# Layer zero's input projections as seven half-size products, with the residual kept in DRAM meanwhile

## The edit

Each of the four projections of 1024 tokens x 512 columns is computed for pairs of token tiles (t and t + 4) as a 2 x 2 block product in the Winograd form of Strassen's method: seven products of 4 blocks of features and 256 columns in place of the equivalent of eight. The values' pair (1, 5) is left whole, as tile 5 was begun in the stage before. The gated queries and keys are formed the same way with 512 columns of tokens. VectorE makes the sums of tokens (`s1` to `s4`) and of weights, and adds the seven products up in SBUF; ScalarE copies the first product out of PSUM. The rotation then reads SBUF. The token sums lie where `g.x` lay, so the stage before stores `g.x` to `x_dram` tile by tile, and it is loaded back behind the projections. Both halves of the output weights are now loaded behind the last projection. The low-rank input is computed by four groups of 32 columns of the array, each summing two of the eight blocks, and the matmul after it, over 128 rows, adds up the four parts.

```diff
+            def put_away(t):
+                sp.wait_ge(xadded, 2 * t + 2)
+                sp.dma_start(g.x_dram[t * P:(t + 1) * P, :], g.x[:, t, :]).then_inc(g.x_sent, 16)
             for t in range(KEPT):
+                put_away(t)
...
+            for t in range(KEPT, NT):
+                put_away(t)
...
+    s1, s2, s3, s4 = (A.at(2048 * i, 4, 512) for i in range(4))
+    w_of = {"av": g.w_first, "aq": wb[0], "ak": wb[1], "bv": wb[0]}
+    c0_of = {"av": 1024, "aq": 0, "ak": 512, "bv": 2560}
+    sums_of = {z: [A.at(o, 4, 256) for o in (41728, 39424, 43008)] for z in ("av", "aq", "ak")}
+    sums_of["bv"] = [A.at(o, 4, 256) for o in (12288, 13312, 43008)]
...
+            def store_pair(block, n):
+                before = 0 if block == "av" else 6
+                for i in (1, 0):
+                    sp.wait_ge(v_made, before + 2 * n + 2 - i)
+                    to = z[tiles_of[block][n] + 4 * i]
+                    c0 = AV if block == "av" else BV
+                    sp.dma_start(to[:, c0:c0 + 512], acc_of[block][n % 2][i]).then_inc(v_out[n % 2], 16)
...
-            sp.wait_ge(mm, BVAL + 8)
-            sp.dma_start(wo[1], blocks_of(w_ab, 0, 512)(1)).then_inc(wo_in[1], 16)
+            store_pair("bv", 3)
+            sp.wait_ge(mm, END)
+            for n in range(2):
+                sp.dma_start(wo[n], blocks_of(w_ab, 0, 512)(n)).then_inc(wo_in[n], 16)
+            sp.dma_start(g.x, g.x_dram.rearrange("(t p) d -> p t d", p=P)).then_inc(x_home, 16)
...
+            def product(p, stationary, moving):
+                bank_free(p)
+                K, N = moving.shape[1], moving.shape[2]
                 for k in range(K):
+                    last = nc.tensor.matmul(g.ps[:, p % 6, 0:N], stationary[:, k, :], moving[:, k, :], start=(k == 0), stop=(k == K - 1))
+                last.then_inc(mm, 1)
+            def first_two(block, n):
+                t, wt = tiles_of[block][n], w_of[block]
+                product(base[block] + nth(n, 0), ht[:, 0:4, t * P:(t + 1) * P], wt[:, 0:4, 0:256])
+                product(base[block] + nth(n, 1), ht[:, 4:8, t * P:(t + 1) * P], wt[:, 4:8, 0:256])
+            def other_five(block, n, last_turns=None):
+                t, wt = tiles_of[block][n], w_of[block]
+                t1, t2, t4 = sums_of[block]
+                own, far = slice(t * P, (t + 1) * P), slice((t + 4) * P, (t + 5) * P)
+                pe.wait_ge(s_made, S_ORDER.index(t) + 1)
+                pe.wait_ge(t_made, 2 * sums_before[block] + 1)
+                product(base[block] + nth(n, 2), s2[:, :, own], t2)
+                product(base[block] + nth(n, 3), s3[:, :, own], wt[:, 0:4, 256:512])
+                product(base[block] + nth(n, 4), s1[:, :, own], t1)
+                if last_turns is not None:
+                    turn(last_turns)
+                pe.wait_ge(t_made, 2 * sums_before[block] + 2)
+                product(base[block] + nth(n, 5), ht[:, 4:8, far], t4)
+                product(base[block] + nth(n, 6), s4[:, :, own], wt[:, 4:8, 256:512])
+                if last_turns is not None:
+                    turn(last_turns + 1)
+            def feature_pair(n):
+                one, two = wb[1][:, :, n * P:(n + 1) * P], wb[1][:, :, 256 + n * P:256 + (n + 1) * P]
+                t1, t2, t4 = b_sums
+                p = BQK + 7 * n
+                product(p, one[:, 0:4, :], ht[:, 0:4, 0:512])
+                product(p + 1, one[:, 4:8, :], ht[:, 4:8, 0:512])
+                pe.wait_ge(s_made, 4)
+                pe.wait_ge(t_made, 2 * (sums_before["b"] + n) + 1)
+                product(p + 2, t2, s2)
+                product(p + 3, two[:, 0:4, :], s3)
+                product(p + 4, t1, s1)
+                pe.wait_ge(t_made, 2 * (sums_before["b"] + n) + 2)
+                product(p + 5, t4, ht[:, 4:8, 512:T])
+                product(p + 6, two[:, 4:8, :], s4)
...
+            product(0, ht[:, :, P:2 * P], g.w_first)
+            first_two("av", 0)
+            first_two("av", 1)
+            other_five("av", 0)
+            other_five("av", 1)
+            first_two("av", 2)
+            other_five("av", 2)
+            pe.wait_ge(consts, 16 * 11)
             for h in range(2):
-                group(BA + h, KD, lambda k: wba[:, k, :], lambda k: ht[:, k, h * 512:(h + 1) * 512], 16)
-            for i in range(8):
-                f, h = i // 2, i % 2
-                group(BQK + i, KD, lambda k: wb[1][:, k, f * P:(f + 1) * P], lambda k: ht[:, k, h * 512:(h + 1) * 512])
+                bank_free(BA + h)
+                for i in range(2):
+                    for j in range(4):
+                        last = nc.tensor.matmul(g.ps[32 * j:32 * j + 32, (BA + h) % 6, :], wba[:, 2 * j + i, :], ht[:, 2 * j + i, h * 512:(h + 1) * 512], start=(i == 0), stop=(i == 1))
+                last.then_inc(mm, 1)
+            pe.wait_ge(floated, 1)
+            nc.tensor.transpose(g.ps[:, 7, 0:NT], pos_r[0:NT, :], g.ident[0:NT, 0:NT]).then_inc(pos_tr, 1)
+            feature_pair(0)
+            feature_pair(1)
             pe.wait_ge(ba_taken, 2)
             for i in range(4):
                 f, h = i // 2, i % 2
-                group(DECAY + i, 1, lambda k: wa[0:16, f * P:(f + 1) * P], lambda k: bat[0:16, h * 512:(h + 1) * 512])
-            for s in range(24):
-                if s % 8 == 0:
-                    pe.wait_ge(w_in[s // 8 % 2], 16 * (s // 16 + 1))
-                tokens(ROT + s, s % 8, wb[s // 8 % 2])
-                if 2 <= s < 18:
-                    turn(s - 2)
-            pe.wait_ge(v_taken, 16)
+                bank_free(DECAY + i)
+                nc.tensor.matmul(g.ps[:, (DECAY + i) % 6, :], wa[:, f * P:(f + 1) * P], bat[:, h * 512:(h + 1) * 512], start=True, stop=True).then_inc(mm, 1)
+            for i, block in enumerate(("aq", "ak", "bv")):
+                pe.wait_ge(w_in[i % 2], 16 * (i // 2 + 1))
+                first_two(block, 0)
+                first_two(block, 1)
+                for n in range(4):
+                    if n >= 2:
+                        first_two(block, n)
+                    s = 8 * i + 2 * (n - 1)
+                    other_five(block, n, s if 0 <= s < 16 else None)
+            pe.wait_ge(taken, taken_before["bv"] + 24)
...
+            def token_sums(t):
+                own = slice(t * P, (t + 1) * P)
+                a11, a12, a21, a22 = ht[:, 0:4, own], ht[:, 4:8, own], ht[:, 0:4, (t + 4) * P:(t + 5) * P], ht[:, 4:8, (t + 4) * P:(t + 5) * P]
+                V.tensor_tensor(s1[:, :, own], a21, a22, ALU.add)
+                V.tensor_tensor(s3[:, :, own], a11, a21, ALU.subtract)
+                dve.drain()
+                V.tensor_tensor(s2[:, :, own], s1[:, :, own], a11, ALU.subtract)
+                dve.drain()
+                V.tensor_tensor(s4[:, :, own], a12, s2[:, :, own], ALU.subtract).then_inc(s_made, 1)
+            def weight_sums(one, two, sums, whole_read=0):
+                t1, t2, t4 = sums
+                V.tensor_tensor(t1, two[:, 0:4, :], one[:, 0:4, :], ALU.subtract)
+                dve.drain()
+                V.tensor_tensor(t2, two[:, 4:8, :], t1, ALU.subtract)
+                if whole_read:
+                    dve.drain()
+                    dve.wait_ge(mm, whole_read)
+                V.tensor_tensor(two[:, 0:4, :], two[:, 4:8, :], two[:, 0:4, :], ALU.subtract).then_inc(t_made, 1)
+                dve.drain()
+                V.tensor_tensor(t4, one[:, 4:8, :], t2, ALU.subtract).then_inc(t_made, 1)
...
+            def third_fourth(block, n):
+                low, high = acc_of[block][n % 2]
+                V.tensor_tensor(low[:, 256:512], p1[n % 2], arrived(base[block] + nth(n, 2))[:, 0:256], ALU.add).then_inc(taken, 1)
+                dve.drain()
+                V.tensor_tensor(high[:, 0:256], low[:, 256:512], arrived(base[block] + nth(n, 3))[:, 0:256], ALU.add).then_inc(taken, 1)
+            def fifth_sixth(block, n):
+                low, high = acc_of[block][n % 2]
+                dve.drain()
+                P5 = arrived(base[block] + nth(n, 4))[:, 0:256]
+                V.tensor_tensor(high[:, 256:512], high[:, 0:256], P5, ALU.add)
+                V.tensor_tensor(low[:, 256:512], low[:, 256:512], P5, ALU.add).then_inc(taken, 1)
+                dve.drain()
+                last = V.tensor_tensor(high[:, 0:256], high[:, 0:256], arrived(base[block] + nth(n, 5))[:, 0:256], ALU.add)
+                last.then_inc(taken, 1)
+                if block in ("av", "bv"):
+                    dve.drain().then_inc(v_made, 1)
+            def seventh(block, n):
+                low, high = acc_of[block][n % 2]
+                dve.drain()
+                V.tensor_tensor(low[:, 256:512], low[:, 256:512], arrived(base[block] + nth(n, 6))[:, 0:256], ALU.add).then_inc(taken, 1)
+                if block in ("av", "bv"):
+                    dve.drain().then_inc(v_made, 1)
...
+            dve.wait_ge(g.x_sent, 16 * NT)
+            token_sums(0)
+            token_sums(2)
+            weights_of("av")
```

(167 more changed lines are left out.)

274 lines of the change are left out of this document (129 added, 145 removed).

## What the kernel has to compute

```python
def rms_norm(x, g):
    return x * lax.rsqrt(jnp.mean(x * x, axis=-1, keepdims=True) + EPS) * g

def retnet_gla_mixer(h, positions, w_in, w_a2, b_a2, ret_g, gla_g, w_out):
    z = h @ w_in                      # (1024 x 1024) @ (1024 x 3600), float32
    aq, ak, av, ag, bq, bk, bv, bg, ba = split(z, widths 512,512,512,512,256,256,512,512,16)
    qa = rotary(heads(aq), positions)
    ka = rotary(heads(ak), positions) * (RET_DK ** -0.5)
    oa = retention_chunkwise(qa, ka, heads(av), log_gamma)
    oa = rms_norm(oa, ret_g) * jax.nn.silu(heads(ag))
    log_alpha = jax.nn.log_sigmoid(ba @ w_a2 + b_a2) / 16     # low-rank input of the decays: ba
    ob = gated_chunkwise(heads(bq) * (GLA_DK ** -0.5), heads(bk), heads(bv), heads(log_alpha))
    ob = rms_norm(ob, gla_g) * jax.nn.silu(heads(bg))
    return jnp.concatenate([oa, ob], axis=-1) @ w_out

# whole computation, x (1, 1024, 1024):
x = first_block(x, ...)                                # attention block; its result is the residual
x = x + retnet_gla_mixer(rms_norm(x, norm_mix_g[0]), ...)   # layer zero's mixer: the change
x = x + swiglu(rms_norm(x, norm_ffn_g[0]), ...)
x = x + hgrn2_mixer(...)
x = x + moe_swiglu(...)
return rms_norm(x, final_norm_g)
```

## The kernel as it stood

| what | value |
|---|---|
| median of three runs | 5452.41 us (5442.26 to 5453.4) |
| the profiled execution, its own time | 5446.74 us |
| the profiled execution, its span | 5444.9 us |
| TensorE matmuls busy | 5283.4 us, 97% of the span |
| VectorE busy | 1509.1 us, 28% |
| ScalarE busy | 1039.6 us, 19% |
| mean granted TensorE clock | 0.983 |
| layer zero's projections | about 765 to 1061 us of the span |

### One profiled run, no edit

The page is one execution under the profiler, slowest core; times in us unless marked ns, Lnnn a source line. Parts: engine busy times, 40 slices in busy tenths (PEclk is TensorE's granted clock), DMA queues, the critical chain, the costliest instruction groups (busy, mean ns, idle before and its releaser), DMA issues. The chain is left out here.

```text
span 5444.9 us, 53682 instructions
## 1 busy us (share of the span) xinstructions
PE 5283.4 (97%) x21071; PEld 3590.1 (66%) x21071; DVE 1509.1 (28%) x2702; ACT 1039.6 (19%) x1832; POOL 68.7 (1%) x92
## 2 busy tenths in 40 slices
PE   8989999999999999999997999999999999999996
PEld 4445544455444444445665888888888888889996
DVE  3334432345233333533664100000000010101113
ACT  3511212133100000431452111101010111111111
POOL 0000000000000000000000000000000000000002
PEclk9999999999999999999998999999999999999998
DMA  5153023311211133442121545454545555555657
GB/s 193 39 185 111 12 75 106 114 52 44 66 46 39 46 108 124 138 137 87 66 90 52 164 137 172 139 169 156 168 143 157 163 167 170 148 178 155 185 166 251
DMA packets 684972, 669.51 MB, mean 123 GB/s; under 512 B 17303, under 2 KB 607130, under 8 KB 682778
## 3 DMA queue, kind: packets, MB, share of 16 engines
q1 hardware_dynamic: 662312, 615.01, 36.0%
q0 software_dynamic: 9680, 35.66, 1.8%
q10 hardware_dynamic: 12834, 16.82, 0.9%
HBM read 564.67 MB, written 102.76 MB: 123 GB/s over the span
## 5 line engine op out<-in xcount | busy, mean ns | idle before, releaser
L3754 PE MATMUL psum<-arena 128*128 128x272 f32 (+4 forms) x7168 | 1568.5, 382 | 7.0 <-issue 4.0
L3754 PEld LDWEIGHTS psum<-arena 128*128 128x128 f32 x7168 | 1362.2, 190 | 212.0 <-issue 8.9
L3770 PE MATMUL psum<-arena 128*128 128x272 f32 (+4 forms) x3584 | 794.7, 382 | 9.5 <-DMA arena<-in_moe_w_down 7.3
L3770 PEld LDWEIGHTS psum<-arena 128*128 128x128 f32 x3584 | 677.7, 190 | 108.6 <-DMA arena<-in_moe_w_down 7.5
L3636 DVE TENSOR_TENSOR arena<-arena,psum 128x512 f32 x224 | 154.1, 688 | 1422.1 <-ACT arena L3696 1422.1
L1379 PE MATMUL psum<-arena 128*128 128x512 f32 x1120 | 480.8, 592 | 0.0
L1379 PEld LDWEIGHTS psum<-arena 128*128 128x128 f32 x1120 | 212.8, 190 | 267.9 <-issue 267.9
L1872 PE MATMUL psum<-arena 128*128 128x512 f32 (+2 forms) x664 | 292.2, 598 | 1.9 <-PEq L99 1.9
L3696 ACT ACT_TABLE_LOAD x112 | 143.7, 1283 | 766.6 <-PE psum L3754 766.6
L1429 PE MATMUL psum<-arena 128*128 128x512 f32 x616 | 265.0, 592 | 0.0
L3696 ACT ACTIVATE arena<-psum 128x512 f32<-128x512 f32 x224 | 133.7, 597 | 573.7 <-PE psum L3754 572.5
(11 more groups left out here) (495 smaller groups left out, 4581.9 us busy)
## 6 DMA issues: line engine op xcount, KB each, us to landing
arena<-in_moe_w_gate SPq DMA_DIRECT2D x112, 1024.0 KB, 5.0
arena<-in_moe_w_up SPq DMA_DIRECT2D x112, 1024.0 KB, 7.5
arena<-in_moe_w_down SPq DMA_DIRECT2D x64, 1792.0 KB, 8.4
y_dram<-zeros SPq DMA_DIRECT2D x1, 22528.0 KB
arena<-in_ab_w_in SPq DMA_DIRECT2D x7, 2048.0 KB, 8.1
z_dram<-arena SPq DMA_DIRECT2D x52, 256.0 KB, 2.2
arena<-z_dram SPq DMA_DIRECT2D x8, 1664.0 KB, 7.0
x_dram<-arena SPq DMA_DIRECT2D x24, 512.0 KB, 4.7
```

The source lines that it names most:

```text
L3754: last = nc.tensor.matmul(g.ps[:, 2 * f + a, 0:N], wup[b][:, k, a * 256 + f * P:a * 256 + (f + 1) * P], xt[:, k, 0:N], start=(k == 0), sto ...
L3770: last = nc.tensor.matmul(g.ps[:, 4 + b, 0:N], wdn[b][:, k, :], hid[:, k, 0:N], start=(k == 0), stop=(k == EF_T - 1))
```

## Forecast, written ahead of the run

TensorE was taken to set the time in the projections: about 40 us of records go, new waits cost 7 us, giving 5419 us from 5452, range 5405 to 5438, faster with chance 0.89.

## Measured

Faster: a run takes 0.68% less time than it did.

| | before | after |
|---|---|---|
| median of the timed runs | 5452.36 us (5442.26 to 5453.4, 4 runs) | 5410.45 us (5404.62 to 5415.48, 4 runs) |
| span of the profiled execution | 5444.9 us | 5413.3 us |
| TensorE busy | 5283.4 us | 5242.6 us |
| VectorE busy | 1509.1 us | 1595.9 us |
| first product of the stage | 765.0 us | 765.3 us |

The ratio after to before is 0.9932, with a 95% interval of 0.992 to 0.9944: the kernel became faster, by 42 us in the medians, and by 37 us (30.5 to 43.6) by the ratio. The forecast was 5419 us, range 5405 to 5438.

The account below looks back on a forecast made before the run.

Parts of the forecast that it names:

- 26 us for fifteen token pairs: Projections: 56 records of 256 columns replace 32 of 512, a pair falling from 13.7 to 12.0 us, 26 us in all.
- 7 us for the features: Features of the gated queries and keys: 16 records of 512 columns dropped, saving 7 us.
- its bound: Projections: narrow records cost slightly over half a wide one; 272-column groups at 0.219 us bound this at 840 x 0.004 = 3 us.
- The forecast of 10 us: Low-rank input: its 32 records cost 13.9 us; if four column groups run side by side, about 10 us go.
- VectorE's sums: Projections: sums and rotations take VectorE about 10 us a pair against TensorE's 13 us, so it keeps up.
- strongest way to no gain: Projections: VectorE's dependent adds hold PSUM banks and set each pair's pace, residual comes late, time 5458 us; no separate chance given.
- 7 us of new waits: TensorE waits at the stage's start, around decays and angles, and at the join to the chunk loop, 7 us together.
- about when they are first needed: Chunk loop: 8 MB of weights and residual, at 2 MB per 8.1 us, land some 35 us in, about when needed.

Follow-up runs that it names:

- the run with 192 columns: Changed kernel with token-pair products using 192 of their 256 columns, output differs; only the stretch was read: 217.6 us, 38.1 us shorter than the changed kernel.

## Review

### Why the prediction was right, and which term was off

**The cause of the gain is TensorE's own time in the projections of layer zero: matmul records that the changed kernel does not run, and about 1.7 us of higher clock.** From the first product of the stage to the first gate product of the chunk loop the kernel took 299.0 us before and 255.7 us after: 43.3 us less, where the matmul records sum to 43.8 us less. At the last output product of the loop the changed kernel was 41.9 us ahead, and the median moved by 42 us. With an eighth product computed again for every pair the same stretch grew by 32.8 us (32.6 by the sum of its records), for twelve pairs only by 20.7 (20.6), with two extra products by 65.6 (65.2). The eighth product and the low-rank input in one group of columns, each put back alone, lengthened the stretch by 32.8 and 10.7 us, together 43.5 us, where the whole change had shortened it by 43.3.

**Seven products in place of eight.** The forecast was 26 us for fifteen token pairs and 7 us for the features, less up to 3 us because records of 256 columns cost more than half of one of 512. Measured: 274.9 us became 241.4 us, 33.5 us. The penalty was smaller than its bound: in an even stretch 40 narrow records take 8.80 us, and less the last one's own 0.38 us that is (8.80 - 0.38)/39 = 0.2159 us from one to the next; 16 wide ones give (7.03 - 0.59)/15 = 0.4293 us. Twice 0.2159 is 0.4318, so 840 records lose 1 us. At these prices the records left out are worth 31.5 us; 1.7 of the other 2.0 us are the clock, told below.

The bound itself rested on a misread row. The forecast took the experts' matmuls of the kernel before, 1568.5 us for 7168 records, for records of 272 columns at 0.219 us. The row says "(+4 forms)": its mean mixes five widths, from 240 to 272 columns. Asked for by form, the same trace has both widths apart:

```profile
L3754 PE MATMUL psum<-arena 128*128 128x272 f32 x1792 | 412.6, 393 | 3.5 <-DMA arena<-in_moe_w_up 3.0 <-issue 0.5
L3754 PE MATMUL psum<-arena 128*128 128x256 f32 x1792 | 387.3, 379 | 1.1 <-issue 1.1
```

A record of 272 columns cost 412.6/1792 = 0.230 us there, so the bound would have been 13 us and not 3; a record of 256 columns cost 0.216 us, which is the price that the changed kernel paid. The small term came out nearly right because the mixed mean lay close to the right row.

**The low-rank input.** The forecast of 10 us was right: 32 records took 13.9 us before and 3.6 us after, a factor of 3.9 for four column groups, and with the eight blocks summed in one group again, and the decays over its 32 rows, the stretch grew by 10.7 us. The Trainium skill, on its page "TensorE: Matmul & The Clock Gate", in the section on packing small matmuls, says that matmuls in separate groups of 32 columns run at the same time, and gives a factor of 2.38 for three of them; here it agrees in kind, with 3.9 for four.

**A gain that the forecast did not have: the clock behind the decays.** Summing the low-rank input in four groups also made the matmul behind it, which gives the decays, run over 128 rows in place of 16. Before, eight records over 16 rows took 3.7 us, and from 888.0 to 891.4 us, right behind them, the granted clock was 0.50, the level of 1.2 GHz: 3.4 us at half speed, 1.7 us lost. In the changed kernel it was 1.00 from 787 to 1019 us, and so it was in the profiles of the four experiments that kept the 128 rows and all columns. With the low-rank input in one group the decays ran over 32 rows, from 870.0 to 873.7 us, and the clock was 0.50 from 873.7 to 877.0 us. The transfers are not the difference: the DMA engines were as busy in the changed kernel behind its decays (share 1.02) as in the other two (1.03). No run changed the rows alone, so that the few rows are the cause is likely and not shown.

**VectorE's sums.** The forecast was that they hide: about 10 us for a pair with its rotations against 13 of TensorE. VectorE was busy 63.0 us from 765 to 1064 us before and 148.0 us from 765 to 1021 us after, and TensorE did not wait for it beyond 1.2 us. While the last twelve pairs ran it was busy 7.8 us of 12.75 us a pair; from 866 to 966 us, where nearly every pair has rotations beside it, 67.7 of 100 us, some 8.6 us a pair. With four more operations of 512 columns a pair for VectorE the stretch grew by only 2.5 us and the time was 5412.94 us. The forecast's strongest way to no gain, that the dependent adds and the six banks set each pair's pace, was therefore not near.

**The term that was off: 7 us of new waits.** The forecast set them at the start, around the decays and at the join to the chunk loop. They measured 43.8 - 43.3 = 0.5 us up to the loop, and in the loop, up to its last output product, 1.1 us were lost, 1.6 us in all; the wrong step was to count a wait for everything new that stands behind the last product. At the start the stored residual had landed 1.0 us after VectorE was ready for it, and its sums were done before TensorE had finished the products that need none. At the join the wait was 0.5 us, before 0.7: the clearing of the states takes 2.6 us of VectorE, but TensorE has 5.6 us of score and gate products before it needs their outcome, and its two waits for queries there, 3.1 us in sum and 2.7 us the longer, are the same before and after. Without this term the sum would have been 5452 - 40 = 5412 us.

**The residual's way back.** The forecast had the 8 MB of weights and residual land some 35 us into the loop, "about when they are first needed". Both halves were off, and both on the safe side, so that no wait came of it. The load of the residual was issued at 1020.9 us and landed 23.5 us later, at 1044.4 us; the first residual sum ran at 1080.5 us, 36 us afterwards. Issues and transfers of the changed kernel from 1019 to 1075 us (KB each, median us to landing):

```profile
arena<-in_ab_w_out SPq DMA_DIRECT2D x2, 2048.0 KB, 11.1
arena<-x_dram SPq DMA_DIRECT2D x1, 4096.0 KB, 23.5
```

The 8 MB took 25 us from 1019.7 us on, 3.1 us a MB with all of them under way together, not the 4 us a MB of a load on its own. The residual sums waited for the output products in all 16 cases, for 50.2 us in sum, exactly as before.

**The clock in the loop.** In the chunk loop's start TensorE has short waits, before and after. The granted clock fell to 0.88 over 1069 to 1097 us before (3.4 us of full clock lost, 0.12 x 28), and to 0.81 over 1026 to 1053 us after (5.1 us, 0.19 x 27): that is about 10 us at 1.2 in place of 2.4 GHz, where it was about 7 before. This 1.7 us is the likely source of the 1.1 us that the loop lost; no run was made on it.

**What stays open.** The whole time follows the stage, but not to the microsecond. The changed kernel's profile has 10.3 us more behind the stage than that of before (4039.3 against 4029.0 us); of this, 5.8 us are the wait for the experts' first gathered tokens (19.0 against 13.2 us). In four profiles the wait was 12.5 to 13.5 us and 4029.0 to 4029.9 us lay behind the stage; in the three with a wait of 18.2 to 19.0 us it was 4032.8 to 4039.3 us. Why the wait is longer in some kernels no run shows. With an eighth product given back in every pair the medians rose by 22 us where the stage grew by 32.8; for twelve pairs it was 18 of 20.7, for two extra products 60 of 65.6, or 24, 23 and 65 us if each is taken against the kernel before as timed beside it. So one of the three, the first, stays 9 us short without a cause shown. The runs of one kernel differ by 2 to 15 us among themselves, and no experiment was aimed at that stretch.

### What to carry to other kernels

Where TensorE is busy without gaps, one product in eight less is worth its records' time in full, as long as each narrower record still costs its share of columns and the engine that takes the sums has room: compare its busy time in a pair with TensorE's, not its share of the whole span. Take the price of the narrower record from a row of its own width: a row that says "+4 forms" has none. Work that is new behind the last product cost next to nothing here, as matmuls were free to run in front of what needed it; look for those before giving such work a price. A sum with few output rows belongs in several column groups side by side: here that was a quarter of the gain for a few lines, 10.3 of 43.3 us.

### What the runs showed of the hardware

- A weight load's duration in the profile isn't its price. Loads of 128 x 128 float32 show a mean of 0.19 us, yet in the run with 192 columns 650 of them took 106.8 us, 0.164 us each, and 651 matmuls 110.2 us. The Trainium skill, "TensorE: Matmul & The Clock Gate", in its section on LDWEIGHTS, gives a load's time in ns as its columns divided by 1.2, which makes 107 ns for 128 columns, an estimate from that page; the run does not speak against it, but it shows no more than that a load's price is at most 0.164 us.
- Several transfers at once moved 362 GB/s from 1019 to 1038 us, against 125 GB/s at the start of the loop before, from 1061 to 1080 us, and TensorE was idle there 0.3 us of 19.
- After eight matmul records over 16 of the array's 128 rows (3.7 us) TensorE's granted clock was 0.50 for the next 3.4 us, and after eight over 32 rows the same; in the six profiles in which these records went over 128 rows it was 1.00 behind them.
- A saving early in a kernel is not passed on to its end to the microsecond: with the same code behind it, a gather of the experts' first tokens held TensorE for about 13 us in four profiles and for about 18.5 us in three others.
